# Hybrid decoder layer on one Trainium2 core: high and low inputs of three block products side by side in one moving operand of 512 columns

## The chip, the core and the metric

The kernel runs on one core of a Trainium2 chip. The metric is the device time of one execution in microseconds, and lower is better. Before the change three runs took between 2731.87 and 2732.51 us, with a median of 2732.09 us.

## The reference

The reference is one decoder layer over 512 tokens of width 2048 in float32: a wide input projection, dilated window attention, a state-space branch, a gated merge, and a SwiGLU feed-forward network with 5632 hidden features. What matters here are two pairs of matrix products on the normalised activations `h`, with both weights cut into tiles:

```
q, k, v, u, gate_a, gate_s = jnp.split(h @ w_in, IN_SPLITS, axis=-1)
merged = jax.nn.sigmoid(gate_a) * attn_branch + jax.nn.sigmoid(gate_s) * ssm_branch
...
f = (jax.nn.silu(h @ w_ffn_gate) * (h @ w_ffn_up)) @ w_ffn_down
```

The two gate columns of `h @ w_in`, and `h @ w_ffn_gate` with `h @ w_ffn_up`, are what the kernel computes in "units".

## The kernel before, in words

**Split precision.** TensorE reads operands in the type F32R here. Each float32 operand is therefore kept as two F32R tensors, a rounded high part and the low rest. A product of a weight tile and an input tile is three matmuls into the same PSUM area: high weight by high input, high weight by low input, low weight by high input. ScalarE (ACT) makes the high part of a weight (`operand_hi`, line 620, one instruction over 128x1024), and VectorE (DVE) subtracts it from the float32 weight to get the low part (`operand_lo`, line 625).

**A unit.** A unit makes 256 output features by 512 tokens over a contraction of 2048. It cuts this in two along each of the three sides and takes seven block products in place of eight, p = 0 to 6, at the price of sums of blocks. The weights' sums are made by DVE in `block_sum` (lines 1964 to 1973, four per unit). The inputs' sums were made once, ahead of all units: they lie in `gs_hi` and `gs_lo` for the gates and in `s_hi` and `s_lo` for the feed-forward network, and the plain inputs lie in `a_hi` and `a_lo`. One product is 8 steps k (of 128 of the contraction) with 3 matmuls each, each with a weight tile of 128x128 and 256 moving columns (`unit_product`, lines 663, 665 and 666), so 24 matmuls a product and 168 a unit. There are 14 units for the gates (the table `MIX`) and 40 for the feed-forward network (`FFN`; its first 512 of 5632 features are made otherwise), 54 in all. They run back to back: while one unit is multiplied, the next one's operands are made, in four slots (`ph.slot`), so an operand's slot comes free when the product four before it has ended.

**Banks.** A unit uses half the PSUM, four banks X, Y, Z and W of 512 columns, of which it fills the first 256. Products 0 and 5 go to X, 2 and 4 to Y, 1 to Z, 3 and 6 to W. ACT copies X after product 0 (`p1_copied`, lines 1446 and 1578). DVE makes `u2 = p1 + Y` after product 2 (lines 2017 and 2222) and `q = p1 + Y` after product 4 (2028 and 2231). The four quarters of the unit's output are then X itself after product 5 (ACT, `c11_read`), `q + W` after product 3 (DVE, c22, lines 2030 and 2235), `q + Z` (DVE, c12, lines 2037 and 2242), and `u2 + W` after product 6 (DVE, c21, lines 1977 and 2194). Product 4 waits for u2, product 5 for the copy of X, product 6 for c22.

**What sets the order.** Every engine's order is written out by hand, and semaphores tie them together. Step p of `mix_product` and `act_product`/`dve_product` names what ACT and DVE do beside product p: ACT makes the high operand of product p+3, DVE the low one of product p+2, and so on. DVE and ACT each work in order, so an instruction that waits holds all behind it. Once in two units DVE also multiplies the finished gates into the merge (lines 1985, 1988 and 1996: three instructions over 128x1024 in two `MIX` units) or the gate by the up projection (line 2201: one in two `FFN` units).

After the gate units the output projection `w_out` follows (`piece_t`, lines 547 to 549), after the feed-forward units the down projection (`piece_d`, lines 699 to 701); both use matmuls of 512 moving columns. Ahead of the gate units stands the projection of the state-space branch (`piece_f`, lines 440 to 444), also with 512.

Of the kernel before, what the change touches and what calls it, by code (L numbers as in the profile page):

```python
# [33 lines left out]
P = 128  # L34
# [66 lines left out]
def build(nc, A, out):  # L101
    ctx = ExitStack()
    with ctx:
# [9 lines left out]
        a_hi = at_kb("a_hi", 0, [P, KT, SEQ], F32R)  # L113
        a_lo = at_kb("a_lo", 32, [P, KT, SEQ], F32R)
# [73 lines left out]
        s_hi = at_kb("s_hi", 132, [P, 3, KT // 2, 2 * P], F32R)  # L188
        s_lo = at_kb("s_lo", 156, [P, 3, KT // 2, 2 * P], F32R)
# [19 lines left out]
        gs_hi = [at_kb(f"gs_hi{i}", kb, [P, KT // 2, 2 * P], F32R) for i, kb in enumerate((100, 116, 144))]  # L209
        gs_lo = [at_kb(f"gs_lo{i}", kb, [P, KT // 2, 2 * P], F32R) for i, kb in enumerate((108, 124, 152))]  # L210
# [17 lines left out]
        class Units:  # L228

            def __init__(self, first, g0, slot0, used, used_b, raws, hi, lo, t_sum, p1, u2, q, sums_hi, sums_lo):  # L230
# [3 lines left out]
                                         x[:, k2, quad[1]]] for x, sums in ((a_hi, sums_hi), (a_lo, sums_lo)))  # L234

# [14 lines left out]
        def two(t):  # L250
# [3 lines left out]
                    mix_t_sum, mix_p1, mix_u2, mix_q, [t[:, :, :] for t in gs_hi], [t[:, :, :] for t in gs_lo])  # L254
        FFN = Units(MIX_UNITS, 1, 2, (B_FF + 16) // 4 + MIX_UNITS // 2, MIX_UNITS // 2, (raw, raw_b),
                    two(w_hi) + two(w_hi_b), two(w_lo) + two(w_lo_b), t_sum, p1_s, u2_s, q_s,
                    [s_hi[:, i] for i in (2, 0, 1)], [s_lo[:, i] for i in (2, 0, 1)])
# [129 lines left out]
        c12_made = sem("c12_made")  # L387
# [240 lines left out]
        def unit_bank(j, name):  # L628
            return ps[:, 4 * ((j + 1) % 2) + "XZYW".index(name), 0:2 * P]

        def unit_product(pe, ph, g, j, p):
# [383 lines left out]
        def _(pe):  # L1015
# [79 lines left out]
            pe.wait_ge(c12_made, START + MIX_UNITS - 1)  # L1095
            pe.wait_ge(c21_made, START + MIX_UNITS - 1)
            for k in range(28):
                if k in (0, 1, 2, 4, 6, 7):
                    pe.wait_ge(mrg_lo, (0, 1, 2, 4, 6, 7).index(k) + 1)
                if k == 8:  # L1100
                    pe.wait_ge(m_made, 7)
                    pe.wait_ge(c11_read, START + MIX_UNITS)
                    pe.wait_ge(c12_made, START + MIX_UNITS)
# [161 lines left out]
        def _(act):  # L1265
# [168 lines left out]
            def mix_product(g, j, p, first, last):  # L1434
# [12 lines left out]
                if p == 5 and last:  # L1447
# [1131 lines left out]
```

## Time and profile before

| | |
|---|---|
| median of 3 runs | 2732.09 us |
| profiled execution, its own time | 2732.42 us |
| its span, first to last instruction | 2730.3 us |
| TensorE busy (PE) | 2708.3 us, 99% |
| VectorE busy (DVE) | 1481.0 us, 54% |
| ScalarE busy (ACT) | 958.7 us, 35% |
| mean granted TensorE clock | 0.999 |

The span is 2.1 us shorter than the execution's own time; what lies around it is not touched here. In the lists of instructions the first number is the start in us from the span's start, the second how long one took. Matmuls are pipelined: the time of one (0.28 us with 256 columns) is longer than the distance to the next, so TensorE's pace is read from the starts, not from the durations.

### The profile page before, as it was taken

How to read it: one execution, taken by the hardware profiler on the slowest of the kernel's cores; microseconds unless marked ns; L12 is line 12 of the kernel's file. 1: busy time of each engine (PE TensorE's matmuls, PEld its weight loads, DVE VectorE, ACT ScalarE, POOL GpSimd, SP SyncE). 2: the span in 40 equal slices, each digit the busy share in tenths (PEclk: the TensorE clock that was granted, in tenths of full speed). 3: DMA queues.
4: the chain of work that ended last, by engine and by line, in shares of the span. 5: the costliest groups of instructions: out<-in, count | busy, mean ns of one | idle time of the engine just before them, and what ended most of it. 6: DMA issues, size and time to landing. Idle time of an engine off the chain costs nothing.

```text
span 2730.3 us, 45218 instructions
## 1 busy us (share of the span) xinstructions
PE 2708.3 (99%) x17885; PEld 2456.9 (90%) x17885; DVE 1481.0 (54%) x1687; ACT 958.7 (35%) x1237; POOL 385.9 (14%) x610
## 2 busy tenths in 40 slices
PE   8999999999999999999999999999999999999998
PEld 7888888888888999988889999999999998888887
DVE  5332332242345788742667777777777763334334
ACT  5222322232333434432534344334343342323223
POOL 3978017761000000000000000000000000000000
PEclk9999999999999999999999999999999999999999
DMA  6443642336433443542434333343333345444443
GB/s 179 144 142 127 126 135 90 100 81 159 155 116 129 149 164 121 193 175 95 147 101 139 100 125 121 107 131 108 116 122 108 133 140 209 140 148 142 147 144 137
DMA packets 261523, 364.78 MB, mean 134 GB/s; under 512 B 23184, under 2 KB 212688, under 8 KB 259888
## 3 DMA queue, kind: packets, MB, share of 16 engines
q1 hardware_dynamic: 232520, 287.89, 32.8%
q0 software_dynamic: 11616, 57.09, 6.9%
q10 hardware_dynamic: 17288, 18.40, 2.0%
q8 instruction: 71, 1.16, 0.2%
q14 instruction: 28, 0.23, 0.0%
HBM read 320.41 MB, written 42.93 MB: 133 GB/s over the span
## 4 chain that ended last, share of the span: by engine, by line
PE 96%; DVE 2%; DMA 1%; issue 1%; ACT 0%; POOL 0%; SPq 0%; DVEq 0%
PE ps L666 13%; PE ps L665 13%; PE ps L663 13%; PE ps L440 8%; PE ps L442 8%; PE ps L444 8%; PE ps L701 6%; PE ps L699 6%; PE ps L700 6%; PE ps L548 2%; PE ps L549 2%; PE ps L547 2%; PE ps L528 2%; PE ps L532 2%; PE ps L530 2%
## 5 line engine op out<-in xcount | busy, mean ns | idle before, releaser
L428 DVE TENSOR_TENSOR w_lo<-raw,w_hi 128x1024 fp32r<-128x1024 f32 x176 | 234.8, 1334 | 509.2 <-ACT w_hi L424 508.8
L424 ACT ACTIVATE w_hi<-raw 128x1024 fp32r<-128x1024 f32 x176 | 186.4, 1059 | 547.7 <-PE ps L444 350.1
L440 PE MATMUL ps<-a_hi,w_hi 128*128 128x512 f32 x640 | 252.1, 394 | 0.0
L442 PE MATMUL ps<-a_lo,w_hi 128*128 128x512 f32 x640 | 249.3, 390 | 0.0
L444 PE MATMUL ps<-a_hi,w_lo 128*128 128x512 f32 x640 | 249.2, 389 | 0.0
L665 PE MATMUL ps<-a_lo,w_hi 128*128 128x256 f32 x872 | 246.8, 283 | 0.0
L666 PE MATMUL ps<-a_hi,w_lo 128*128 128x256 f32 x872 | 246.8, 283 | 0.0
L663 PE MATMUL ps<-a_hi,w_hi 128*128 128x256 f32 x872 | 246.8, 283 | 0.0
L676 DVE TENSOR_TENSOR f_lo<-f_raw,f_hi 128x512 fp32r<-128x512 f32 x84 | 58.2, 693 | 260.5 <-ACT f_hi L672 260.5
L665 PE MATMUL ps<-a_lo,w_hi_b 128*128 128x256 f32 x640 | 181.1, 283 | 0.0
L666 PE MATMUL ps<-a_hi,w_lo_b 128*128 128x256 f32 x640 | 181.1, 283 | 0.0
L663 PE MATMUL ps<-a_hi,w_hi_b 128*128 128x256 f32 x640 | 181.1, 283 | 0.0
L663 PEld LDWEIGHTS ps<-a_hi,w_hi 128*128 128x128 f32 x872 | 167.4, 192 | 0.0
L665 PEld LDWEIGHTS ps<-a_lo,w_hi 128*128 128x128 f32 x872 | 167.4, 192 | 0.0
L666 PEld LDWEIGHTS ps<-a_hi,w_lo 128*128 128x128 f32 x872 | 167.4, 192 | 0.0
L672 ACT ACTIVATE f_hi<-f_raw 128x512 fp32r<-128x512 f32 x84 | 53.0, 631 | 308.9 <-PE ps L701 308.9
L440 PEld LDWEIGHTS ps<-a_hi,w_hi 128*128 128x128 f32 x640 | 120.2, 188 | 27.6 <-issue 2.1
L620 ACT ACTIVATE w_hi<-raw 128x1024 fp32r<-128x1024 f32 x81 | 85.5, 1055 | 165.0 <-PE ps L666 76.9
L444 PEld LDWEIGHTS ps<-a_hi,w_lo 128*128 128x128 f32 x640 | 120.1, 188 | 25.3
L442 PEld LDWEIGHTS ps<-a_lo,w_hi 128*128 128x128 f32 x640 | 120.2, 188 | 23.9
L663 PE MATMUL ps<-s_hi,w_hi_b 128*128 128x256 f32 x480 | 135.8, 283 | 0.0
L665 PE MATMUL ps<-s_lo,w_hi_b 128*128 128x256 f32 x480 | 135.8, 283 | 0.0
(415 smaller groups left out, 7786.8 us busy)
## 6 DMA issues: line engine op xcount, KB each, us to landing
raw<-in_w_in SPq DMA_DIRECT2D x124, 512.0 KB, 3.6
raw<-in_w_ffn_gate SPq DMA_DIRECT2D x88, 512.0 KB, 4.5
raw<-in_w_ffn_down SPq DMA_DIRECT2D x88, 512.0 KB, 3.9
raw_b<-in_w_ffn_up SPq DMA_DIRECT2D x80, 512.0 KB, 5.6
f_raw<-f_d SPq DMA_DIRECT2D x88, 256.0 KB, 2.7
raw<-in_w_out SPq DMA_DIRECT2D x32, 512.0 KB, 3.8
mix_raw_b<-in_w_in SPq DMA_DIRECT2D x28, 512.0 KB, 5.1
f_d<-f_t ACTq DMA_DIRECT2D x22, 512.0 KB, 2.8
```

The costliest lines, as they stand in the source:

```text
L424: nc.scalar.activation(w_hi[:, m % 2, :], raw[:, m % 4, :], ACT.Copy).then_inc(hi_ready, 1)
L428: nc.vector.tensor_tensor(w_lo[:, m % 2, :], raw[:, m % 4, :], w_hi[:, m % 2, :].bitcast(F32), ALU.subtract).then_inc(lo_ready, 1)
L440: nc.tensor.matmul(o, wh[:, k, cols], x_hi[:, kt0 + k, :], start=first and k == 0, stop=False, skip_group_check=halves)
L442: nc.tensor.matmul(o, wh[:, k, cols], x_lo[:, kt0 + k, :], start=False, stop=False, skip_group_check=halves)
L444: mm = nc.tensor.matmul(o, wl[:, k, cols], x_hi[:, kt0 + k, :], start=False, stop=last and k == 3, skip_group_check=halves)
L620: nc.scalar.activation(by_kt(ph.hi[ph.slot(j, i)]), operand(ph, j, i), ACT.Copy).then_inc(unit_hi, 1)
L663: nc.tensor.matmul(o, wh[:, k, :], ph.x_hi[p][:, k, :], start=p < 4 and k == 0, stop=False, skip_group_check=True)
L665: nc.tensor.matmul(o, wh[:, k, :], ph.x_lo[p][:, k, :], start=False, stop=False, skip_group_check=True)
L666: mm = nc.tensor.matmul(o, wl[:, k, :], ph.x_hi[p][:, k, :], start=False, stop=k == KT // 2 - 1, skip_group_check=True)
L699: nc.tensor.matmul(o, f_hi[n % 2][:, toks], wh[:, d, :], start=first, stop=False)
L700: nc.tensor.matmul(o, f_hi[n % 2][:, toks], wl[:, d, :], start=False, stop=False)
L701: mm = nc.tensor.matmul(o, f_lo[n % 2][:, toks], wh[:, d, :], start=False, stop=last)
```

## The change

For products 1, 3 and 6 the matmuls "high weight by high input" and "high weight by low input" become one matmul: the high and low inputs are laid side by side and given as one moving operand of 512 columns, and the two results fall into the two halves of the bank. The third matmul (low weight by high input, 256 columns) adds to the first half as before. The sums of inputs get a layout with high and low in one run of 512 (`gs_both`, `s_both`); product 6 reads plain inputs, so its operand is two runs of 256 out of `a_both`. Products 0, 2, 4 and 5 stay as they were.

The halves have to be added up. After product 3, ACT copies the second halves of Z and W (`zw_copied`, 128x512) into the output row, and DVE adds the first halves (`zw_made`, 128x512). After product 4, DVE adds q to both quarters in one instruction over 128x512, where before it made c22 and c12 in two of 128x256. c21 becomes two additions of 128x256, the second of which waits for the first (`c21_half`). Product 6 waits for `zw_made` in place of c22; the banks are ordered X, Y, Z, W, so that Z and W are neighbours.

```diff
@@ -110,8 +110,8 @@
-        a_hi = at_kb("a_hi", 0, [P, KT, SEQ], F32R)
-        a_lo = at_kb("a_lo", 32, [P, KT, SEQ], F32R)
+        a_both = at_kb("a_both", 0, [P, 2, KT, SEQ], F32R)
+        a_hi, a_lo = (a_both[:, i, :, :] for i in range(2))
@@ -185,8 +185,8 @@
-        s_hi = at_kb("s_hi", 132, [P, 3, KT // 2, 2 * P], F32R)
-        s_lo = at_kb("s_lo", 156, [P, 3, KT // 2, 2 * P], F32R)
+        s_both = at_kb("s_both", 132, [P, 3, KT // 2, 2, 2 * P], F32R)
+        s_hi, s_lo = (s_both[:, :, :, i, :] for i in range(2))
@@ -206,8 +206,8 @@
-        gs_hi = [at_kb(f"gs_hi{i}", kb, [P, KT // 2, 2 * P], F32R) for i, kb in enumerate((100, 116, 144))]
-        gs_lo = [at_kb(f"gs_lo{i}", kb, [P, KT // 2, 2 * P], F32R) for i, kb in enumerate((108, 124, 152))]
+        gs_both = [at_kb(f"gs_both{i}", kb, [P, KT // 2, 2, 2 * P], F32R) for i, kb in enumerate((100, 116, 144))]
+        gs_hi, gs_lo = ([t[:, :, i, :] for t in gs_both] for i in range(2))
@@ -227,11 +227,15 @@
                                          x[:, k2, quad[1]]] for x, sums in ((a_hi, sums_hi), (a_lo, sums_lo)))
+                self.x_both = {1: [sums_both[0][:, k] for k in range(KT // 2)],
+                               3: [sums_both[2][:, k] for k in range(KT // 2)],
+                               6: [a_both[:, :, KT // 2 + k, quad[1]] for k in range(KT // 2)]}
@@ -626,7 +634,26 @@
                                     ).then_inc(unit_lo, 1)
 
         def unit_bank(j, name):
-            return ps[:, 4 * ((j + 1) % 2) + "XZYW".index(name), 0:2 * P]
+            return ps[:, 4 * ((j + 1) % 2) + "XYZW".index(name), 0:2 * P]
+
+        def unit_bank_halves(j, name):
+
+            return ps[:, 4 * ((j + 1) % 2) + "XYZW".index(name), :].rearrange("p (a n) -> p a n", a=2)
+
+        def unit_bank_all(j, name):
+
+            return ps[:, 4 * ((j + 1) % 2) + "XYZW".index(name), :]
+
+        def unit_zw(j, half):
+
+            b = 4 * ((j + 1) % 2)
+            return ps[:, b + 2:b + 4, quad[half]]
+
+        def halves(row):
+            return row.rearrange("p (t n) -> p t n", t=2)
+
+        def both_halves(t):
+            return t.unsqueeze(1).broadcast_to([P, 2, 2 * P])
 
         def unit_product(pe, ph, g, j, p):
 
@@ -655,14 +682,20 @@
             if p == 5:
                 pe.wait_ge(p1_copied, u + START + 1)
             if p == 6:
-                pe.wait_ge(c22_made, u + START + 1)
+                pe.wait_ge(zw_made, u + START + 1)
             o = unit_bank(j, "XZYWYXW"[p])
             slot = ph.slot(j, p)
             wh, wl = by_kt(ph.hi[slot]), by_kt(ph.lo[slot])
+            wide = (unit_bank_halves if p == 6 else unit_bank_all)(j, "XZYWYXW"[p])
             for k in range(KT // 2):
-                nc.tensor.matmul(o, wh[:, k, :], ph.x_hi[p][:, k, :], start=p < 4 and k == 0, stop=False,
-                                 skip_group_check=True)
-                nc.tensor.matmul(o, wh[:, k, :], ph.x_lo[p][:, k, :], start=False, stop=False, skip_group_check=True)
+                if p in ph.x_both:
+                    nc.tensor.matmul(wide, wh[:, k, :], ph.x_both[p][k], start=p < 4 and k == 0, stop=False,
+                                     skip_group_check=True)
+                else:
+                    nc.tensor.matmul(o, wh[:, k, :], ph.x_hi[p][:, k, :], start=p < 4 and k == 0, stop=False,
+                                     skip_group_check=True)
+                    nc.tensor.matmul(o, wh[:, k, :], ph.x_lo[p][:, k, :], start=False, stop=False,
+                                     skip_group_check=True)
                 mm = nc.tensor.matmul(o, wl[:, k, :], ph.x_hi[p][:, k, :], start=False, stop=k == KT // 2 - 1,
                                       skip_group_check=True)
             mm.then_inc(product, 1)
@@ -1092,7 +1125,7 @@
             for j in range(2):
                 for p in range(7):
                     unit_product(pe, MIX, 3, j, p)
-            pe.wait_ge(c12_made, START + MIX_UNITS - 1)
+            pe.wait_ge(zw_made, START + MIX_UNITS - 1)
             pe.wait_ge(c21_made, START + MIX_UNITS - 1)
             for k in range(28):
                 if k in (0, 1, 2, 4, 6, 7):
...
@@ -1576,6 +1616,16 @@
                     act.wait_ge(product, PROD0 + FFN.times7(g, j) + 1)
                     act.wait_ge(q_made, START + u)
                     nc.scalar.activation(p1_s[:, :], unit_bank(j, "X"), ACT.Copy).then_inc(p1_copied, 1)
+                if p == 4:
+                    a = j // 2
+                    act.wait_ge(product, PROD0 + FFN.times7(g, j) + 4)
+                    if j % 2 == 0:
+                        act.wait_ge(f_made, START + 2 * g + a)
+                        row = f_sg[:, 1, :]
+                    else:
+                        act.wait_ge(f_stored[a], START + 16 * g)
+                        row = f_t[:, a, 1, :]
+                    nc.scalar.activation(halves(row), unit_zw(j, 1), ACT.Copy).then_inc(zw_copied, 1)
                 if p == 6:
                     a = j // 2
                     act.wait_ge(product, PROD0 + FFN.times7(g, j) + 6)
...
@@ -2187,11 +2243,17 @@
                     sum_split_lo(2)
 
             def unit_out(j, f, th):
-                return (f_t[:, j // 2] if j % 2 else f_sg[:, :])[:, f, quad[th]]
+                return unit_row(j, f)[:, quad[th]]
+
+            def unit_row(j, f):
+                return (f_t[:, j // 2] if j % 2 else f_sg[:, :])[:, f, :]
 
             def c21(g, j):
+                u, o = FFN.at(g, j), unit_out(j, 0, 1)
                 dve.wait_ge(product, PROD0 + FFN.times7(g, j) + 7)
-                tt(unit_out(j, 0, 1), u2_s[:, :], unit_bank(j, "W"), ALU.add).then_inc(c21_made, 1)
+                tt(o, u2_s[:, :], unit_bank(j, "W"), ALU.add).then_inc(c21_half, 1)
+                dve.wait_ge(c21_half, u + 1)
+                tt(o, o, unit_bank_halves(j, "W")[:, 1, :], ALU.add).then_inc(c21_made, 1)
 
             def gate_times_up(g, j):
                 u, a = FFN.at(g, j), j // 2
@@ -2224,22 +2286,25 @@
                     block_sum(FFN, g, j, 4)
                 if p == 4:
                     operand_lo(dve, FFN, g, j, 6)
+                    dve.wait_ge(product, PROD0 + FFN.times7(g, j) + 4)
+                    dve.wait_ge(zw_copied, u + 1)
+                    row = halves(unit_row(j, 1))
+                    tt(row, row, unit_zw(j, 0), ALU.add).then_inc(zw_made, 1)
                     if not end:
                         block_sum(FFN, ng, nj, 1)
                 if p == 5:
                     dve.wait_ge(product, PROD0 + FFN.times7(g, j) + 5)
                     tt(q_s[:, :], p1_s[:, :], unit_bank(j, "Y"), ALU.add).then_inc(q_made, 1)
                     dve.wait_ge(q_made, START + u + 1)
-                    if j % 2:
-                        dve.wait_ge(f_stored[j // 2], START + 16 * g)
-                    tt(unit_out(j, 1, 1), q_s[:, :], unit_bank(j, "W"), ALU.add).then_inc(c22_made, 1)
+                    dve.wait_ge(zw_made, START + u + 1)
+                    row = halves(unit_row(j, 1))
+                    tt(row, row, both_halves(q_s[:, :]), ALU.add).then_inc(c22_made, 1)
                     if not end:
                         operand_lo(dve, FFN, ng, nj, 0)
                         block_sum(FFN, ng, nj, 3)
                     else:
                         down_lo(dve, 0, 0)
                 if p == 6:
-                    tt(unit_out(j, 1, 0), q_s[:, :], unit_bank(j, "Z"), ALU.add).then_inc(c12_made, 1)
                     if not end:
                         operand_lo(dve, FFN, ng, nj, 1)
                         block_sum(FFN, ng, nj, 2)
```

The gate units get the same edits as the feed-forward ones (lines 1476 to 1487, 2025 to 2030 and 2072 to 2093 of the changed kernel), and the waits for `c12_made` elsewhere become waits for `zw_made` or `q_made`.

TensorE, last step of product 0 and start of product 1 of the first gate unit (`w_hi` and `w_lo` are weights, `gs_...` input sums), before:

```order
L663 MATMUL ps<-a_hi,w_hi 128x256
L665 MATMUL ps<-a_lo,w_hi 128x256
L666 MATMUL ps<-a_hi,w_lo 128x256
L634 REGISTER_ALU
L663 MATMUL ps<-gs_hi_154,w_hi 128x256
L665 MATMUL ps<-gs_lo_157,w_hi 128x256
L666 MATMUL ps<-gs_hi_154,w_lo 128x256
```

The same place in the changed kernel:

```order
L695 MATMUL ps<-a_both,w_hi 128x256
L697 MATMUL ps<-a_both,w_hi 128x256
L699 MATMUL ps<-a_both,w_lo 128x256
L661 REGISTER_ALU
L692 MATMUL ps<-gs_both_152,w_hi 128x512
L699 MATMUL ps<-gs_both_152,w_lo 128x256
L692 MATMUL ps<-gs_both_152,w_hi 128x512
```

Three matmuls of 256 columns have become one of 512 and one of 256; from then on they alternate through the product.

DVE, from product 2's end to product 0 of the next unit in a feed-forward unit (`raw` and `raw_b` are landed weights, `t_sum` one of their sums), before:

```order
L2222 TENSOR_TENSOR u_s<-p_s,ps 128x256
L625 TENSOR_TENSOR w_lo<-raw,w_hi 128x1024
L1973 TENSOR_TENSOR raw<-raw 128x8x128
L625 TENSOR_TENSOR w_lo_b<-raw,w_hi_b 128x1024
L1964 TENSOR_TENSOR t_sum<-raw_b 128x1024
L2231 TENSOR_TENSOR q_s<-p_s,ps 128x256
L2235 TENSOR_TENSOR f_sg<-q_s,ps 128x256
L625 TENSOR_TENSOR w_lo_b<-raw_b,w_hi_b 128x1024
L1967 TENSOR_TENSOR raw_b<-raw_b 128x8x128
L2242 TENSOR_TENSOR f_sg<-q_s,ps 128x256
L625 TENSOR_TENSOR w_lo<-raw_b,w_hi 128x1024
```

The same place now:

```order
L2284 TENSOR_TENSOR u_s<-p_s,ps 128x256
L633 TENSOR_TENSOR w_lo<-raw,w_hi 128x1024
L2023 TENSOR_TENSOR raw<-raw 128x8x128
L633 TENSOR_TENSOR w_lo_b<-raw,w_hi_b 128x1024
L2292 TENSOR_TENSOR f_sg<-f_sg,ps 128x512
L2014 TENSOR_TENSOR t_sum<-raw_b 128x1024
L2297 TENSOR_TENSOR q_s<-p_s,ps 128x256
L2301 TENSOR_TENSOR f_sg<-f_sg,q_s 128x512
L633 TENSOR_TENSOR w_lo_b<-raw_b,w_hi_b 128x1024
L2017 TENSOR_TENSOR raw_b<-raw_b 128x8x128
L633 TENSOR_TENSOR w_lo<-raw_b,w_hi 128x1024
```

An addition over 128x512 (line 2292, `zw_made`) stands ahead of `t_sum`, c22 has grown to 128x512 (line 2301), and c12 (line 2242 before) is gone.

## Rows read from the trace of the kernel before

**Rows 1.** The page: the span, and busy time by engine.

```profile
span 2730.3 us, 45218 instructions
PE 2708.3 (99%) x17885; PEld 2456.9 (90%) x17885; DVE 1481.0 (54%) x1687; ACT 958.7 (35%) x1237; POOL 385.9 (14%) x610
```

**Rows 2.** TensorE's longest wait of the whole span: us in total, times, longest.

```profile
PE ps L1019 <- DMA gain_rows<-in_norm_ffn_pre: 7.0, 1, 7.0
```

**Rows 3.** Stretches: busy (x) of PE, PEld, DVE, ACT, POOL (last: PE alone), clock, DMA.

```profile
860.00:1145.00 285.00, 285.00 (x2293) 281.30 (x2292) 225.52 (x238) 117.58 (x150) 11.64 (x22) 1.00 0.45 148
1450.00:1950.00 500.00, 500.00 (x4169) 500.00 (x4168) 374.69 (x409) 201.80 (x251) 0.00 (x0) 1.00 0.36 119
2300.00:2700.00 400.00, 400.00 (x1766) 1.00 0.43 144
```

**Rows 4.** Instructions in order of time, TensorE, as the gate units begin.

```profile
881.38 0.28 PE L663 MATMUL ps<-a_hi,w_hi 128*128 128x256 f32 x1
881.49 0.28 PE L665 MATMUL ps<-a_lo,w_hi 128*128 128x256 f32 x1
881.61 0.28 PE L666 MATMUL ps<-a_hi,w_lo 128*128 128x256 f32 x1
```

**Rows 5.** The same, as the down projection begins: first and sixth matmul of 512 columns.

```profile
2244.38 0.40 PE L699 MATMUL ps<-w_hi_b,f_hi 128*128 128x512 f32 x1
...
2245.54 0.39 PE L701 MATMUL ps<-w_hi_b,f_lo 128*128 128x512 f32 x1
```

**Rows 6.** DVE in a feed-forward and a gate stretch (groups; idle before them last).

```profile
L2222 DVE TENSOR_TENSOR u_s<-p_s,ps 128x256 f32<-128x256 f32 x40 | 16.9, 422 | 102.7 <-PE ps L666 102.7
L2017 DVE TENSOR_TENSOR mix_u<-mix_p,ps 128x256 f32<-128x256 f32 x14 | 5.9, 422 | 20.9 <-PE ps L666 20.9
```

**Rows 7.** DVE in order of time in a gate unit; idle before it in brackets.

```profile
930.53 0.42 DVE L2017 TENSOR_TENSOR mix_u<-mix_p,ps 128x256 f32<-128x256 f32 x1 [0.89 <-PE ps L666]
...
935.49 1.22 DVE L1964 TENSOR_TENSOR mix_t_sum<-mix_raw_b 128x1024 f32<-128x1024 f32 x1
936.62 0.41 DVE L2028 TENSOR_TENSOR mix_q<-mix_p,ps 128x256 f32<-128x256 f32 x1
937.07 0.42 DVE L2030 TENSOR_TENSOR sg<-mix_q,ps 128x256 f32<-128x256 f32 x1
937.41 1.22 DVE L625 TENSOR_TENSOR w_lo<-mix_raw_b,w_hi 128x1024 fp32r<-128x1024 f32 x1
...
943.49 1.23 DVE L625 TENSOR_TENSOR mix_lo_b<-mix_raw_b,mix_hi_b 128x1024 fp32r<-128x1024 f32 x1 [1.12 <-ACT mix_hi_b L620]
```

**Rows 8.** Groups of other lines: us busy, mean ns of one.

```profile
L2152 DVE TENSOR_TENSOR o_gain<-ps,gain_o 128x512 f32<-128x512 f32 x16 | 10.8, 688 | 5.2 <-ACT o_sq L1602 5.1
L1602 ACT ACTIVATE o_sq<-ps 128x512 f32<-128x512 f32 x16 | 9.6, 598 | 17.3 <-PE ps L720 17.2
```

**Rows 9.** ACT, then DVE, in order of time beside product 4 of a feed-forward unit.

```profile
1731.95 1.06 ACT L620 ACTIVATE w_hi_b<-raw 128x1024 fp32r<-128x1024 f32 x1 [4.71 <-PE ps L666]
1732.92 1.04 ACT L620 ACTIVATE w_hi_b<-raw_b 128x1024 fp32r<-128x1024 f32 x1
1733.04 1.22 DVE L625 TENSOR_TENSOR w_lo_b<-raw,w_hi_b 128x1024 fp32r<-128x1024 f32 x1 [1.20 <-ACT w_hi_b L620]
```

**Rows 10.** TensorE, the first matmul of products 0 and 2 in the next gate unit.

```profile
941.85 0.28 PE L663 MATMUL ps<-a_hi,w_hi 128*128 128x256 f32 x1
947.61 0.28 PE L663 MATMUL ps<-gs_hi,mix_hi_b 128*128 128x256 f32 x1
```

**Rows 11.** The stage after the gate units: TensorE's first matmul, DVE's operand for it.

```profile
1163.61 0.40 PE L547 MATMUL ps<-w_hi,a_hi 128*128 128x512 f32 x1
1162.10 1.23 DVE L428 TENSOR_TENSOR w_lo<-raw,w_hi 128x1024 fp32r<-128x1024 f32 x1 [0.21 <-ACT w_hi L424]
```

**Rows 12.** Attention scores: min/median/max ns of one matmul.

```profile
L916 PE MATMUL ps<-k_t,q_t x32: 590/593/595, 314.8 to 581.8; 128*128 128x512 f32 x32
```

**Rows 13.** The page, DMA issues: KB each, median us to landing.

```profile
f_d<-f_t ACTq DMA_DIRECT2D x22, 512.0 KB, 2.8
```

More of the change, by code:

```diff
@@ L228, in build, with __init__ @@
         class Units:
-            def __init__(self, first, g0, slot0, used, used_b, raws, hi, lo, t_sum, p1, u2, q, sums_hi, sums_lo):
+            def __init__(self, first, g0, slot0, used, used_b, raws, hi, lo, t_sum, p1, u2, q, sums_hi, sums_lo,
+                         sums_both):
                 self.first, self.g0, self.slot0, self.used, self.used_b = first, g0, slot0, used, used_b
@@ L386, in build @@
         c11_read = sem("c11_read")
-        c12_made = sem("c12_made")
+        zw_copied = sem("zw_copied")
+        zw_made = sem("zw_made")
+        c21_half = sem("c21_half")
         c21_made = sem("c21_made")
@@ L636, in unit_product @@
                 pe.wait_ge(c11_read, u + START - 1)
-                pe.wait_ge(c12_made, u + START - 1)
+                pe.wait_ge(zw_made, u + START - 1)
                 if ph is FFN and j == 1:
@@ L1102, in _ @@
                     pe.wait_ge(c11_read, START + MIX_UNITS)
-                    pe.wait_ge(c12_made, START + MIX_UNITS)
+                    pe.wait_ge(zw_made, START + MIX_UNITS)
                     pe.wait_ge(c21_made, START + MIX_UNITS)
@@ L1446, in mix_product @@
                     nc.scalar.activation(MIX.p1[:, :], unit_bank(j, "X"), ACT.Copy).then_inc(p1_copied, 1)
+                if p == 4:
+                    act.wait_ge(product, PROD0 + MIX.times7(g, j) + 4)
+                    if first and j == 0:
+                        act.wait_ge(gl_stored, 16 * 7)
+                    if j >= 2:
+                        act.wait_ge(m_made, 2 * g + 1)
+                    elif not (isinstance(g, int) and g == 0):
+                        act.wait_ge(m_made, 2 * g)
+                    nc.scalar.activation(halves(sg[j % 2][:, 1, :]), unit_zw(j, 1), ACT.Copy).then_inc(zw_copied, 1)
                 if p == 5 and last:
@@ L1764, in _ @@
                 dve.sem_inc(free, START)
-            for free in (p1_copied, u2_made, q_made, c11_read, c12_made, c21_made, c22_made):
+            for free in (p1_copied, u2_made, q_made, c11_read, zw_made, c21_made, c22_made):
                 dve.sem_inc(free, START)
@@ L2021, in mix_product @@
                     operand_lo(dve, MIX, g, j, 6)
+                    dve.wait_ge(product, PROD0 + MIX.times7(g, j) + 4)
+                    dve.wait_ge(zw_copied, u + 1)
+                    row = halves(sg[j % 2][:, 1, :])
+                    tt(row, row, unit_zw(j, 0), ALU.add).then_inc(zw_made, 1)
                     if not last:
@@ L2226, in dve_product @@
                     operand_lo(dve, FFN, g, j, 6)
+                    dve.wait_ge(product, PROD0 + FFN.times7(g, j) + 4)
+                    dve.wait_ge(zw_copied, u + 1)
+                    row = halves(unit_row(j, 1))
+                    tt(row, row, unit_zw(j, 0), ALU.add).then_inc(zw_made, 1)
                     if not end:
```

27 lines of the change are left out of this document (15 added, 12 removed).

## The prediction, made before the changed kernel had run

> **What bounds the kernel now.** Start with busy time by engine [rows 1]: TensorE works in 2708.3 of 2730.3 us, VectorE (DVE) in 54%. Then the waits [rows 2]: TensorE's longest one, 7.0 us, is at the very start, and in the stretches of the units it is busy all the time, 285.00 of 285.00 us and 500.00 of 500.00 us, at the full granted clock of 1.00, that is 2.4 GHz [rows 3]. So the time is the sum of the distances from one matmul to the next, and the durations must not be added, since matmuls overlap. The stretches give those distances: 500 us with 4169 matmuls of 256 columns is 0.1199 us each; 400 us with 1766 of 512 columns is 0.2265 us each [rows 3]. Between them 256 columns cost 0.1066 us, which is 2.4 columns a nanosecond, and 0.0133 us comes with every matmul and its weight load, whatever its width. The change goes for that part.
>
> **What TensorE loses and gains.** In products 1, 3 and 6 each of 8 steps has two matmuls of 256 columns replaced by one of 512, with the same weight tile. That is 2 x 0.1199 - 0.2265 = 0.0134 us a step. There are 14 + 40 = 54 units, with 3 products of 8 steps: 1296 steps, and 1296 x 0.0134 = 17.3 us. A fused product takes 8 x (0.2265 + 0.1199) = 2.77 us in place of 2.88, a unit 19.83 in place of 20.15.
>
> Those distances are of streams of one width, and now 512 and 256 alternate. Only the places where one stage hands over to the next show a change of width. After 512-column matmuls the first one of 256 columns is followed at 0.11 us, and two take 0.23 us [rows 4]: a narrow one may cost 0.115 rather than 0.120. After narrow ones, the first five distances of 512-column matmuls average (2245.54 - 2244.38) / 5 = 0.232 us [rows 5], so a wide one may cost 0.232. The pair of a step is then between 0.2265 + 0.115 = 0.3415 and 0.232 + 0.120 = 0.352, against 0.3598 before: a gain of 1296 x 0.0183 = 23.7 us, or of 10.1 us. I take 17.3, the value of the long streams: the two departures have opposite signs and about cancel in an alternating stream (0.115 + 0.232 = 0.347, against 0.346).
>
> The Trainium skill has another figure for the fixed part. Its page "TensorE: Matmul & The Clock Gate", section "Back-to-back issue gap", gives the spacing of an isolated warm matmul as its columns over 2.4 GHz and about 2.5 ns. By that a fused step gains 2.5 ns, an estimate of 3.2 us in all. The rows of this kernel show 13 ns at both widths, and the sum above goes by them.
>
> Product 6 alone has a moving operand of two runs of 256, 32 KB apart. No moving operand of this trace has two runs. From below nothing is gained by that; from above the nearest row is the slowest 512-column matmul, the attention scores at 593 ns against 390 for the others [rows 5, 12], 0.20 us more. I take zero, since the columns read and written are as many as in a single run; the upper end is a rival below.
>
> **What DVE and ACT get to do.** DVE's instructions overlap by some 0.08 us: 128x1024 costs 936.62 - 935.49 = 1.13 us, 128x256 costs 0.34 us, and one that needs its predecessor's result 0.45 us (q, then c22) [rows 7]. 128x512 takes 0.69 us [rows 8], so 0.60 in sequence. Per unit:
> - `zw_made`, 128x512 out of PSUM: +0.60.
> - c22 over 128x512 in place of 128x256: +0.26. c12 gone: -0.34.
> - c21's second addition, which waits for the first: 0.45 + 0.34 - 0.34 = +0.45.
> - DVE's wait for ACT's copy `zw_copied`. ACT makes the high parts of operand 6 and of the next operand 0 from 1731.95 and 1732.92; a third instruction would start at 1733.88, and takes 0.60 us [rows 8, 9]: done at 1734.48. DVE has done its low part by 1733.04 + 1.14 = 1734.18. Wait: 0.30.
>
> Together +1.27 us a unit. Upper end, with nothing overlapped: 0.69 + 0.35 - 0.34 + 0.52 + 0.60 (all of ACT's copy) = 1.82.
>
> What covers it is DVE's idle time ahead of u2, which is real waiting for TensorE, once a unit: 102.7 / 40 = 2.57 us in feed-forward units, 20.9 / 14 = 1.49 in gate units [rows 6]. The faster product stream takes 0.32 from that. Feed-forward: 2.25 us of cover for 1.27 (1.82 at worst), so DVE catches up in every unit and TensorE waits for nothing. Gates: 1.17 us of cover for 1.27. DVE falls behind by 0.10 a unit, 1.4 us over 14 units. Before TensorE feels this the lead of the operands must be used up: operand 0 is done at 938.63 and read at 941.85, operand 2 is done at 944.72 and read at 947.61 [rows 7, 10], 3.22 and 2.89 us. From the lead of operand 2 go the work now ahead of it (0.30 + 0.60 + 0.26 - 0.34 = 0.82), the earlier reading (0.32), and what the unit with only 0.89 us of idle time [rows 7] carries over, (1.27 + 0.32) - 0.89 = 0.70. Some 1.05 us are left for a lateness that reaches 1.4 in the last unit: at most 0.4 us of waiting. I cost it at nothing; at the upper end it is 14 x 0.65 - 1.05 = 8.0 us.
>
> ACT gains one copy of 0.60 us a unit and is busy 201.80 of 500.00 us [rows 3]. The copy stands in step 4, where ACT next waits for product 4's end; behind it is operand 1's high part, due only at the next unit's product 1. It now asks in step 4, not in step 6, for the output row to be free: f_t's store starts at least one unit earlier and lands in 2.8 us [rows 13]. Product 4's wait for u2 and product 6's for `zw_made` each have a whole product, 2.8 us, behind the event that starts the chain; `zw_made` has two. Where the gate units end, the next stage's first operand is ready at 1162.10 + 1.23 = 1163.33 for 1163.61 [rows 11]; product 6 ends 0.11 earlier relative to its start, so 0.17 is left. ACT is released for it by product 5's end, and DVE has lost c12 ahead of it. Cost zero, 0.3 us if that cover is gone. The down projection reads its banks in turn, c21's last: zero.
>
> **The sum.** The profiled execution took 2732.4 us (span 2730.3), 0.3 over the median of the three runs. 2732.4 - 17.3 = 2715.1; against the median 2714.8. I say 2715.0.
>
> **Rivals.**
> - *Widths alternate badly or well.* Ends above: 10.1 us of gain gives 2722.3, 23.7 gives 2708.7. For it: the unsteady distances at both handovers. Against: they even out within six matmuls. Chance 0.18 for landing more than 4 us from 2715, both sides together.
> - *DVE comes too late in the gate units.* The upper prices give 8.0 us of waiting, 2723.1. For: it has no reserve there. Against: every price used is of the same kind of instruction. It would decide from 1.17 us a unit on. Chance 0.08.
> - *The fixed part stays.* If alternating widths cost what the missing matmul gave back but for the few nanoseconds of a start, the gain is between none and 3 us: some 2729 to 2732. Against: 13 ns at both widths. The page named above would have it at its 3.2 us. Chance 0.06.
> - *Slower: product 6's two runs.* If TensorE fetches the operand of two runs at the pace of the score matmuls, 0.2265 + 0.20 = 0.43 us a step, 54 x 8 x 0.20 = 88 us are added: 2803. It turns the whole change into a loss from 3 x 0.0134 = 0.040 us more per step of product 6. For: no such operand has been seen here. Against: both runs are long, and 593 ns belongs to operands that are not F32R. Chance 0.04.
>
> My forecast itself, 2715 within 4 us, has 0.62; 0.02 is left for what I don't see. A measurement of this kernel can tell about 0.2%, 5.5 us, from no change. Faster by more than that takes in the forecast, the first two rivals: 0.88. Within it 0.07, slower 0.05. The range from 2708.5 to 2724.5 holds the forecast and the first two rivals.
>
> **What would show it.** TensorE with some 1296 fewer matmuls and busy 100% in the units; pairs at 0.346 us; unit after unit at 19.83 us; no wait of TensorE for `w_lo` or `mix_lo`; DVE's idle time ahead of u2 down to about 1 us in feed-forward and to about nothing in gate units. Wrong: a new wait of TensorE on a low operand, or distances in product 6 other than in 1 and 3.

## The result, and the profile after

The changed kernel takes 2723.7 us (median of 8 runs, 2723.32 to 2724.55) against 2732.64 us before (8 runs in the same series): 8.9 us less. The ratio is 0.9968, with a 95% interval of 0.9957 to 0.9979. The prediction said 2715.0, a gain of 17.3 us. The time lies within its range of 2708.5 to 2724.5, but the gain is half of what was forecast.

The profiled execution's page begins with the span and the busy time by engine:

```profile
span 2722.8 us, 42869 instructions
PE 2700.1 (99%) x16589; PEld 2388.1 (88%) x16589; DVE 1533.6 (56%) x1741; ACT 980.0 (36%) x1291; POOL 385.9 (14%) x610
```

TensorE has 16589 matmuls for 17885 [rows 1], which is the 1296 fused ones exactly. DVE has 53 us more to do, ACT 21. The two stretches of units, with the columns of [rows 3], are still without a gap:

```profile
1450.00:1950.00 500.00, 500.00 (x3603) 471.88 (x3602) 402.28 (x438) 211.94 (x277) 0.00 (x0) 1.00 0.36 118
860.00:1143.00 283.00, 283.00 (x1977) 264.48 (x1976) 235.35 (x249) 121.50 (x161) 11.66 (x22) 1.00 0.44 147
```

TensorE is busy 500.00 of 500.00 us at the full clock. A unit has 144 matmuls now, so it takes 144 x 500 / 3603 = 19.98 us. Before it was 168 x 500 / 4169 = 20.15 us, and 19.83 were forecast. (From the start of one unit to the start of the next it is 20.00 us now and 20.16 before.) So the gain fell short where no engine waits, in the distance from one matmul to the next. The instructions of TensorE in order of time (start, duration) show one fused product, number 1 or 3, from its first matmul to the first of the next product:

```profile
1699.64 0.28 PE L699 MATMUL ps<-a_both,w_lo 128*128 128x256 f32 x1
1699.76 0.40 PE L692 MATMUL ps<-s_both,w_hi_b 128*128 128x512 f32 x1
1700.00 0.28 PE L699 MATMUL ps<-s_both,w_lo_b 128*128 128x256 f32 x1
1700.11 0.40 PE L692 MATMUL ps<-s_both,w_hi_b 128*128 128x512 f32 x1
1700.36 0.28 PE L699 MATMUL ps<-s_both,w_lo_b 128*128 128x256 f32 x1
1700.47 0.40 PE L692 MATMUL ps<-s_both,w_hi_b 128*128 128x512 f32 x1
1700.71 0.28 PE L699 MATMUL ps<-s_both,w_lo_b 128*128 128x256 f32 x1
1700.82 0.40 PE L692 MATMUL ps<-s_both,w_hi_b 128*128 128x512 f32 x1
...
1702.47 0.28 PE L699 MATMUL ps<-s_both,w_lo_b 128*128 128x256 f32 x1
1702.60 0.28 PE L695 MATMUL ps<-s_both,w_hi_b 128*128 128x256 f32 x1
```

Three steps take 1700.82 - 1699.76 = 1.06 us, 0.3533 a step, where 0.3464 were forecast and 0.3598 stood before. The next three take the same. Averaged over the trace, a wide matmul is followed after 0.233, 0.241 and 0.236 us in turn. Taken over all 1296 steps, the wide distance is 0.2366 us and the narrow one 0.1174, which makes 0.3540. The product above takes 2.84 us, the mean of all is 2.832.

The added work of VectorE and ScalarE shows in these groups of DVE; the first two rows answer to [rows 6], idle time before the instruction stands last:

```profile
L2284 DVE TENSOR_TENSOR u_s<-p_s,ps 128x256 f32<-128x256 f32 x40 | 16.8, 421 | 47.2 <-PE ps L699 47.2
L2070 DVE TENSOR_TENSOR mix_u<-mix_p,ps 128x256 f32<-128x256 f32 x14 | 5.8, 418 | 3.1 <-PE ps L699 3.0
L2292 DVE TENSOR_TENSOR f_sg<-f_sg,ps 128x512 f32<-128x512 f32 x20 | 13.7, 687 | 4.9 <-ACT f_sg L1628 4.9
L2078 DVE TENSOR_TENSOR sg<-sg,ps 128x512 f32<-128x512 f32 x14 | 9.6, 686 | 3.3 <-ACT sg L1487 3.0 <-PE ps L699 0.3
```

DVE's idle time ahead of u2 went from 2.57 to 47.2 / 40 = 1.18 us in a feed-forward unit, and from 1.49 to 3.1 / 14 = 0.22 us in a gate unit. The wait for ACT's copy is 4.9 / 20 = 0.24 us. This is the forecast's picture: no wait of TensorE for an operand of a unit is listed, and no two starts in the units lie more than 0.241 us apart, which is a wide distance. But the mean of 0.22 us hides something. The first two gate units have 1.73 and 0.72 us of idle time ahead of u2; from the third on every other one has none, and the rest 0.28 at most.

### The profile page after: what moved, and what is told of

It reads as the page before. It is cut to its first block, busy times and chain, and to the rows that moved or that the text cites. A ratio compares the mean times of both kernels' runs of the same rounds, so it can differ in the third digit from the quotient of the medians.

```text
span 2722.8 us, 42869 instructions
## 1 busy us (share of the span) xinstructions
PE 2700.1 (99%) x16589; PEld 2388.1 (88%) x16589; DVE 1533.6 (56%) x1741; ACT 980.0 (36%) x1291; POOL 385.9 (14%) x610
## 4 chain that ended last, share of the span: by engine, by line
PE 96%; DVE 2%; issue 1%; ACT 1%; DMA 0%; POOL 0%; ACTq 0%; DVEq 0%
PE ps L699 13%; PE ps L692 11%; PE ps L448 8%; PE ps L452 8%; PE ps L450 8%; PE ps L697 8%; PE ps L695 8%; PE ps L732 6%; PE ps L733 6%; PE ps L734 6%; PE ps L556 2%; PE ps L557 2%; PE ps L555 2%; PE ps L536 2%; PE ps L540 2%; PE ps L538 2%
## 5 line engine op out<-in xcount | busy, mean ns | idle before, releaser
L448 PE MATMUL ps<-a_both,w_hi 128*128 128x512 f32 x640 | 252.1, 394 | 0.0
L450 PE MATMUL ps<-a_both,w_hi 128*128 128x512 f32 x640 | 249.3, 389 | 0.0
L452 PE MATMUL ps<-a_both,w_lo 128*128 128x512 f32 x640 | 249.2, 389 | 0.0
L699 PE MATMUL ps<-a_both,w_lo 128*128 128x256 f32 x872 | 246.2, 282 | 0.0
L697 PE MATMUL ps<-a_both,w_hi 128*128 128x256 f32 x656 | 185.6, 283 | 0.0
L695 PE MATMUL ps<-a_both,w_hi 128*128 128x256 f32 x656 | 185.5, 283 | 0.0
L699 PE MATMUL ps<-a_both,w_lo_b 128*128 128x256 f32 x640 | 180.7, 282 | 0.0
L699 PEld LDWEIGHTS ps<-a_both,w_lo 128*128 128x128 f32 x872 | 166.6, 191 | 0.0
L448 PEld LDWEIGHTS ps<-a_both,w_hi 128*128 128x128 f32 x640 | 120.2, 188 | 27.7 <-issue 2.1
L452 PEld LDWEIGHTS ps<-a_both,w_lo 128*128 128x128 f32 x640 | 120.1, 188 | 25.2
L450 PEld LDWEIGHTS ps<-a_both,w_hi 128*128 128x128 f32 x640 | 120.2, 188 | 23.9
L697 PE MATMUL ps<-a_both,w_hi_b 128*128 128x256 f32 x480 | 135.8, 283 | 0.0
L695 PE MATMUL ps<-a_both,w_hi_b 128*128 128x256 f32 x480 | 135.7, 283 | 0.0
L699 PE MATMUL ps<-s_both,w_lo 128*128 128x256 f32 x480 | 135.2, 282 | 0.0
L699 PE MATMUL ps<-s_both,w_lo_b 128*128 128x256 f32 x480 | 135.2, 282 | 0.0
```

The source lines that it names most:

```text
L448: nc.tensor.matmul(o, wh[:, k, cols], x_hi[:, kt0 + k, :], start=first and k == 0, stop=False, skip_group_check=halves)
L450: nc.tensor.matmul(o, wh[:, k, cols], x_lo[:, kt0 + k, :], start=False, stop=False, skip_group_check=halves)
L452: mm = nc.tensor.matmul(o, wl[:, k, cols], x_hi[:, kt0 + k, :], start=False, stop=last and k == 3, skip_group_check=halves)
L699: mm = nc.tensor.matmul(o, wl[:, k, :], ph.x_hi[p][:, k, :], start=False, stop=k == KT // 2 - 1, skip_group_check=True)
```

## The experiments

The question was why a step costs 0.3533 us. **Theory:** a matmul's distance depends on the widths of its neighbours, so alternating 512 and 256 is dearer than the long streams from which the forecast was made. **Rivals:** the place is slow (what is read, or the PSUM columns written), or a part of the shortfall is lateness of VectorE and ScalarE. An expectation's "theory" and "rival" are forms of these. All kernels start from the changed one, and `wide` is its fused matmul's output. Each series' own runs of before had medians between 2732.09 and 2732.80 us.

**e1, e12: all of the change but the fused matmul.**

```diff
-    nc.tensor.matmul(wide, wh[:, k, :], ph.x_both[p][k], start=p < 4 and k == 0, ...
+    nc.tensor.matmul(o, wh[:, k, :], ph.x_hi[p][:, k, :], start=p < 4 and k == 0, ...
+    nc.tensor.matmul(unit_bank_halves(...)[:, 1, :], wh[:, k, :], ph.x_lo[p][:, k, :],
+                     start=p < 4 and k == 0, ...        (e12: start=False)
```

> The change with the fused matmul split again into two of 256 columns that write the two halves of the bank; banks, copies and additions of the change stay. Theory (the shortfall is TensorE's pace where widths alternate): TensorE is back at 0.120 us a matmul and the time at that of before, 2732 to 2733 us. Rival (part of the shortfall is lateness of VectorE or ScalarE in their added work): the time lies above before by what is lost there, 2735 us or more, with a new wait of TensorE.

> As in e1 the fused matmul is split into two of 256 columns, but only the first of them begins the accumulation in its bank, the second one joins. In e1 both begin it; if a begin covers the whole bank, e1 lost the first step's high by high part of products 1 and 3. The times of TensorE can't depend on it: 2732.2 us again, so that all of the change's gain is the fused matmul's and all of its added work on VectorE and ScalarE is hidden. Rival: more than 2735 us.

In e1 the second half begins an accumulation of its own, by which the first step's high by high part of products 1 and 3 is left out; in e12 nothing is. Measured: e1 2732.18 us, ratio 0.9999 (0.9990 to 1.0008); e12 2732.23 us, ratio 0.9998 (0.9988 to 1.0007). In e12 the stretch from 1450 to 1950 us is that of before to the matmul:

```profile
1450.00:1950.00 500.00, 500.00 (x4169) 1.00 0.36 119
```

So copies, additions and new waits cost TensorE nothing here, and the 8.9 us are the fused matmul's alone. In the change TensorE is faster than in e12, by 0.16 us a unit, but there no start is late either, as said above. The rival of lateness falls.

**e3: the narrow matmul adds to the other half of the bank.**

```diff
+    if p in ph.x_both:
+        o = unit_bank_halves(j, "XZYWYXW"[p])[:, 1, :]
     mm = nc.tensor.matmul(o, wl[:, k, :], ph.x_hi[p][:, k, :], ...
```

> The narrow matmul of products 1, 3 and 6 adds to the second half of the bank in place of the first. Rival (the narrow matmul and the next wide one meet in the same PSUM columns and wait for each other): the wide distance changes by several ns, and 1296 of them move the time by 5 us or more, either way. Theory (the order of widths alone sets it): the same distances of 0.233, 0.241, 0.236 us and 2723.7 us.

Measured: 2723.09 us, ratio 0.9969 (0.9958 to 0.9980), with the same distances as in the change, 0.233, 0.241 and 0.236 us behind the wide ones. Which PSUM columns meet does not matter.

**e2, e4, e5, e7: the same matmuls in another order.** Within products 1, 3 and 6 only the order changes; in all four the operands, outputs and counts are those of the change. The runs of equal width are r = 8, 2 and 4 long:

```diff
+    for k0 in range(0, KT // 2, r):
+        for k in range(k0, k0 + r):
+            nc.tensor.matmul(wide, wh[:, k, :], ph.x_both[p][k], start=p < 4 and k == 0, ...
+        for k in range(k0, k0 + r):
+            mm = nc.tensor.matmul(o, wl[:, k, :], ph.x_hi[p][:, k, :], ...
```

e7 has the order W NN WW NN WW NN WW NN W (W wide, N narrow).

> The same matmuls as the change, but in products 1, 3 and 6 the eight wide ones come first and then the eight narrow ones, so the width changes once in a product and not at every matmul. Theory (each change of width costs, and long streams keep 0.2267 and 0.120 us): a product takes about 2.79 us in place of 2.83, and 162 of them give about 6.5 us: 2717 us. Rival (the wide matmul is slow in this place for what it reads and writes, whatever its neighbours): wide ones stay near 0.237 us and the time at 2723.7.

> Two wide matmuls, then two narrow ones, four times a product: half as many changes of width as in the change. Theory (a price per change of width): half of the 6.7 ns a step that the change pays over 0.3467 us comes back, 4.3 us: 2719.4 us. Other form of the theory (each entry into wide matmuls costs what the two handovers of the kernel before showed, some 20 ns, as soon as the run is long enough): no gain over the change, 2723 to 2725 us. Rival (place, not order): 2723.7.

> Four wide matmuls, then four narrow ones, twice a product. Theory, in the form that the runs so far leave: wide matmuls behind narrow ones start 0.233, 0.236, 0.228, 0.233 us apart before they reach 0.227, and the first narrow ones behind wide ones give back 0.113 and 0.119. A product is then 2 x (0.930 + 0.472) = 2.804 us, between that of runs of two (2.787) and the change's (2.832), and the time 2719.5 to 2720 us. Rival (only the number of changes of width counts): between runs of two and runs of eight, 2716.9 to 2718.3 us, with 2.79 us a product.

> Order of widths in products 1, 3 and 6: one wide, two narrow, then two wide and two narrow in turn, and one wide at the end. Eleven matmuls' order is that of runs of two; only the ends differ. Theory: the distances inside are those of runs of two, and the first wide one, alone, costs 0.233; the time is within 1.5 us of runs of two, 2717 us. Rival (a single wide matmul between narrow ones is what is dear, 0.241): two such places a product cost 0.01 us each, 3 us in all: 2720 us.

| order | time, us | ratio to before (95%) | one fused product, us |
|---|---|---|---|
| single, as in the change | 2723.70 | 0.9968 (0.9957 to 0.9979) | 2.832, and 0.005 less in each of the three narrow products behind |
| runs of 2 (e4) | 2716.98 | 0.9945 (0.9931 to 0.9959) | 2.787 |
| runs of 4 (e5) | 2720.04 | 0.9955 (0.9941 to 0.9969) | 2.807 |
| runs of 8 (e2) | 2718.29 | 0.9949 (0.9935 to 0.9962) | 2.793 |
| single ends (e7) | 2716.76 | 0.9942 (0.9929 to 0.9956) | 2.803, and 0.016 less in each of the three narrow products behind |

The product times are means of all starts in each trace; 8 x (0.2267 + 0.1200) = 2.774 us would be the steady paces. The profile of runs of two (e4), TensorE in order of time, with like matmuls merged:

```profile
1700.49 0.63 PE L693 MATMUL ps<-s_both,w_hi 128*128 128x512 f32 x2
1700.96 0.39 PE L696 MATMUL ps<-s_both,w_lo 128*128 128x256 f32 x2
1701.19 0.63 PE L693 MATMUL ps<-s_both,w_hi 128*128 128x512 f32 x2
1701.65 0.40 PE L696 MATMUL ps<-s_both,w_lo 128*128 128x256 f32 x2
1701.88 0.63 PE L693 MATMUL ps<-s_both,w_hi 128*128 128x512 f32 x2
...
1703.28 0.28 PE L700 MATMUL ps<-a_both,w_hi 128*128 128x256 f32 x1
```

Two wide ones take 0.47 us and the two narrow ones behind them 0.23, not 0.24: the four steps from 1700.49 to 1701.88 take 1.39 us, 0.348 a step. Runs of eight (e2) show one entry into wide matmuls only:

```profile
1703.55 2.00 PE L693 MATMUL ps<-s_both,w_hi 128*128 128x512 f32 x8
1705.39 1.11 PE L696 MATMUL ps<-s_both,w_lo 128*128 128x256 f32 x8
1706.35 0.28 PE L700 MATMUL ps<-a_both,w_hi 128*128 128x256 f32 x1
```

The eight wide ones take 1.84 us, 0.230 each, since the first five are slower, as in [rows 5]. The theory holds in that order alone moves the time, by up to 6.9 us. But the price is not one per change of width: e4 with eight changes a product is faster than e5 with four and than e2 with two. My expectations met e5, whose price was worked out from distances already seen, and missed e4 by 2.4 us and e2 by 1.3. The time of e7 was met too, but not for the reason given: behind its single first wide matmul the distances are 0.118, 0.121, 0.237 and 0.235 us, not those of runs of two, its product is 0.016 us dearer than e4's, and the narrow products behind give that back.

**e6: no change of width within a product.** The third matmul becomes wide too, by which the product of both low parts is added.

```diff
-    mm = nc.tensor.matmul(o, wl[:, k, :], ph.x_hi[p][:, k, :], ...
+    mm = nc.tensor.matmul(wide, wl[:, k, :], ph.x_both[p][k], ...
```

> In products 1, 3 and 6 the third matmul becomes wide as well: low weight by high and low input side by side, which adds the product of both low parts. No width changes within a product. Theory (a steady stream of wide matmuls keeps its 0.2267 us in this place too, in product 6 with its two runs as well): a product takes 3.65 us, 0.82 more than in the change, and 162 of them 132 us: about 2855 to 2857 us with the first six slower ones. Rival (the place makes wide matmuls slow, 0.237 us): 3.79 us a product, 2878 us.

Measured: 2856.23 us, ratio 1.0452 (1.0436 to 1.0468); a product takes 3.654 us. Inside it the wide matmuls keep their steady pace:

```profile
1699.62 0.39 PE L692 MATMUL ps<-s_both,w_hi 128*128 128x512 f32 x1
...
1700.98 0.39 PE L692 MATMUL ps<-s_both,w_hi 128*128 128x512 f32 x1
```

That is six distances in 1.36 us, 0.2267 each, with the fused matmul's operands and output of the change. Time and product are as expected. The rival of a slow place falls for good.

**e8, e9, e10, e11: other widths.** The second width is cut or widened, in the form

```diff
-    mm = nc.tensor.matmul(o, wl[:, k, :], ph.x_hi[p][:, k, :], ...
+    mm = nc.tensor.matmul(o[:, 0:n], wl[:, k, :], ph.x_hi[p][:, k, 0:n], ...
```

with n = 128 (e8) and 192 (e9), and with `wide[:, 0:384]` and `x_both[p][k][:, 0:384]` for products 1 and 3 in e10. In e11 the high weight's matmul has those 384 columns as well, in all steps but the first.

> The change with the narrow matmul of products 1, 3 and 6 cut to the first 128 of its 256 columns; the other 128 columns' part of low weight by high input is left out. It asks what a short matmul between wide ones costs. If columns and a fixed part add up: 53 ns less a step, 2723.7 - 1296 x 0.053 = 2655 us. If a weight load sets a floor under every matmul whatever stands before it (the 128-column matmuls of attention are 0.11 us apart): nearly nothing less, 2715 to 2724 us. If the excess of the alternating order also hangs on the narrow one's length, the pair is not 0.300 us but apart from that by several ns.

> The change with the narrow matmul of products 1, 3 and 6 cut to 192 of its 256 columns; the rest of low weight by high input is left out. Columns and a fixed part alone give 0.320 us a step. With 256 columns the alternating order takes 0.353 (0.007 over its sum of 0.347), with 128 it took 0.340 (0.047 over 0.293). If a weight load that a short matmul can't hide sets a floor of 0.113 us for the short one, a step takes 0.340 and a product 2.72 us; if the excess shrinks evenly with width, 0.320 + 0.027 = 0.347 and 2.77 us.

> The change with the third matmul of products 1 and 3 widened to 384 columns (half of low weight by low input comes in as well); product 6 as in the change. Widths still change at every matmul, 512 and 384. Theory, if any change of width has its price: more than 0.2267 + 0.1733 = 0.400 us a step, 3.20 us a product, by some 0.05 us a product as in the change. Rival (only a short matmul, whose time is near that of the weight load, makes the next one late): 3.20 us and no more than the 0.02 to 0.03 of the entry from narrow ones.

> In products 1 and 3 both matmuls of steps 1 to 7 have 384 columns: the same 768 columns a step as the change, divided evenly (of high weight by low input the last 128 columns are left out, of low weight by low input 128 come in). Step 0 has 512 and 384. If alternation of widths makes the excess: 7 x 0.3467 + 0.400 = 2.83 us a product in steady pace, with the entry 2.85. If the excess belongs to the amount of columns a step, 7 x 0.3533 + 0.400 = 2.87 or more.

Times: e8 2709.38 us (ratio 0.9914, 0.9899 to 0.9929), e9 2712.26 (0.9925, 0.9896 to 0.9953), e10 2773.07 (1.0147, 1.0118 to 1.0177), e11 2725.62 (0.9974, 0.9963 to 0.9985). (e9 and e10 have two runs each.) They compute different amounts, so the steps are what to compare. From e10, then from e11:

```profile
1703.50 0.40 PE L692 MATMUL ps<-s_both,w_hi_b 128*128 128x512 f32 x1
1703.74 0.34 PE L700 MATMUL ps<-s_both,w_lo_b 128*128 128x384 f32 x1
1703.91 0.40 PE L692 MATMUL ps<-s_both,w_hi_b 128*128 128x512 f32 x1
1704.15 0.34 PE L700 MATMUL ps<-s_both,w_lo_b 128*128 128x384 f32 x1
1704.33 0.40 PE L692 MATMUL ps<-s_both,w_hi_b 128*128 128x512 f32 x1
```

```profile
1706.50 0.33 PE L693 MATMUL ps<-s_both,w_hi 128*128 128x384 f32 x1
1706.67 0.33 PE L704 MATMUL ps<-s_both,w_lo 128*128 128x384 f32 x1
...
1708.23 0.28 PE L699 MATMUL ps<-a_both,w_hi 128*128 128x256 f32 x1
```

e11's last five steps take 1708.23 - 1706.50 = 1.73 us, 0.346 each: the same 768 columns as in a step of the change, evenly divided, and no excess. Its first five matmuls are slower, as the wide ones behind narrow ones are in e2, here by 0.033 us together. So its whole product takes 2.860 us, between the 2.85 and the 2.87 of the two expectations; the settled steps decide between them. e10's two steps take 0.83 us, 0.414, over the 0.400 of columns and fixed parts. A product takes 3.292 us, 0.09 over the sum of 3.20 where 0.05 were expected. The table gives the settled step of each trace against its sum of columns / 2.4 and 0.0133 us for each matmul:

| widths of a step | measured, us | sum, us | excess, us |
|---|---|---|---|
| 512, 512 (e6) | 0.4533 | 0.4533 | 0 |
| 512, 384 (e10) | 0.4133 | 0.4000 | 0.013 |
| 384, 384 (e11) | 0.3467 | 0.3467 | 0 |
| 512, 256 (the change) | 0.3533 | 0.3467 | 0.007 |
| 512, 192 (e9) | 0.3443 | 0.3200 | 0.024 |
| 512, 128 (e8) | 0.3400 | 0.2933 | 0.047 |

Once settled, equal widths have no excess, and unequal ones all have one. It is not only a matter of short matmuls: 384 columns take 0.173 us alone and still cost 0.013 beside 512. Below 256 columns little is gained any more: from 256 to 128 columns 0.053 us of streaming would be saved by the sum, and 0.013 is. In e8 the short one is followed after 0.06 us and the wide one only after 0.28. The weight loads (PEld), each for the next matmul, tell more. First e8, then the loads of e9:

```profile
1700.83 0.22 PE L700 MATMUL ps<-s_both,w_lo 128*128 128x128 f32 x1
1700.83 0.19 PEld L692 LDWEIGHTS ps<-s_both,w_hi 128*128 128x128 f32 x1
1700.89 0.44 PE L692 MATMUL ps<-s_both,w_hi 128*128 128x512 f32 x1
1700.94 0.19 PEld L700 LDWEIGHTS ps<-s_both,w_lo 128*128 128x128 f32 x1
1701.17 0.22 PE L700 MATMUL ps<-s_both,w_lo 128*128 128x128 f32 x1
1701.17 0.19 PEld L695 LDWEIGHTS ps<-a_both,w_hi 128*128 128x128 f32 x1
```

```profile
1700.96 0.19 PEld L692 LDWEIGHTS ps<-s_both,w_hi 128*128 128x128 f32 x1
1701.07 0.19 PEld L700 LDWEIGHTS ps<-s_both,w_lo 128*128 128x128 f32 x1
1701.30 0.19 PEld L692 LDWEIGHTS ps<-s_both,w_hi 128*128 128x128 f32 x1
```

In the change, the load for the next matmul starts 2 to 5 ns behind a matmul's start. Here the one that follows a wide matmul's recorded start comes 0.05 us behind it in e8 and 0.02 in e9, as if the wide one really began only then. In both runs this load stands 0.108 us behind the load before it, with 128 as with 192 columns, and mostly 0.232 to 0.243 ahead of the next. So the short matmul's place in the step is 0.108 us at either width, and what differs between e8 and e9 (0.3400 and 0.3443) lies in the wide one's place. In the units of e8 and e9 no two loads start closer than that. That the load is what holds the wide matmul up is a reading of these rows, and no run tests it alone. By the steps alone e9 would have decided nothing, since 0.3443 stands between its expectations of 0.340 and 0.347. e8's expectations missed: 2655 us by the sum and 2715 or more by a floor, against 2709.4.

e8 and e9 show one thing more. Their first gate units take some 19.70 and 19.76 us, but from the eighth or ninth on they take up to 20.22 and 20.05. VectorE is late there, as the longest such place in e8 shows:

```profile
1059.33 0.22 PE L700 MATMUL ps<-a_both,mix_lo_b 128*128 128x128 f32 x1
1059.91 0.35 PE L695 MATMUL ps<-a_both,mix_hi_b 128*128 128x256 f32 x1 [0.35 <-DVE mix_lo_b L633]
```

Over the 14 gate units that is 1.7 us in e8 and 1.0 in e9; the 40 feed-forward units stay at 19.70 and 19.76.

## Why the prediction was right or wrong

- **What bounds the kernel: right.** TensorE's distances set the time, before and after.
- **The price of a step: wrong, and here the forecast failed.** The step is the sentence "I take 17.3, the value of the long streams: the two departures have opposite signs and about cancel in an alternating stream". The departures at the handovers [rows 4, 5] were real, but they don't cancel. A wide matmul between narrow ones averages 0.2366 us, not 0.2265, and a narrow one 0.1174, not 0.1199. By the starts in both traces a fused product takes 2.832 us where 2.880 stood, 0.0060 us a step instead of the 0.0134 forecast, so 1296 steps give 7.8 us. Some 5 ns for each narrow product behind a fused one (most of it where its third and fourth matmuls are followed after 0.117 and 0.118), 54 x 3 x 0.005 = 0.8 us, make it 8.6 of the 8.9 measured. Even the forecast's lower end, 10.1 us, was a little too high. It took the mean of the first five wide distances behind narrow ones, 0.232; in the alternating stream the distances of 0.233, 0.241 and 0.236 repeat to the product's end.
- **First rival, "widths alternate badly": this is what happened,** 2722.3 us against 2723.7, with a chance of 0.18 for both its sides. The profile of before already had the row that spoke for it, and the forecast gave more weight to streams that the new code does not contain. The measured time lies inside the range by 0.8 us only.
- **The fixed part stays: wrong as a rival.** The gain is 8.9 us, and e11 and e6 show where widths are equal that 13 ns come with every matmul and so leave with it. The page "TensorE: Matmul & The Clock Gate" of the Trainium skill, section "Back-to-back issue gap", gives about 2.5 ns for an isolated warm matmul. The traces here do not agree: they show 13.3 ns at 256, 384 and 512 columns.
- **Two runs in product 6: costs nothing, as taken.** Product 6 takes 2.832 us, as products 1 and 3 do, and in e6 all three take 3.654.
- **VectorE and ScalarE: right in that TensorE does not wait, but nearer the edge than it looks.** 1.39 us of idle time were used up in a feed-forward unit (2.57 - 1.18) where 1.27 and the quicker products' share of 0.32 were forecast (that share came out at 0.16), and 1.27 in a gate unit. The wait for ACT's copy was 0.24 us against 0.30. e12 and the starts of the change show that nothing of it reaches TensorE. The rival of a late DVE did not come about in the change. It did in e8 and e9, where units are faster. The forecast worked with 0.89 us of idle time in a poor gate unit before; the ninth had only 0.38:

```profile
1051.58 0.42 DVE L2017 TENSOR_TENSOR mix_u<-mix_p,ps 128x256 f32<-128x256 f32 x1 [0.38 <-PE ps L666]
```

**The better version** is e4 or e7: the same instructions with two wide matmuls and two narrow ones in turn, 2717.0 and 2716.8 us, some 15 us below before and 7 below the change. The two can't be told apart. They keep most of the forecast's gain of 17.3 us. Their gate units take 19.88 us without a late start, but from the third gate unit on DVE's idle time ahead of u2 is 0.03 us or nothing. So they have hardly a reserve there, and a still faster TensorE would be held up in the gate units, as e8 and e9 show.

**What stays open** is what in TensorE makes the excess. The runs show that it depends on the widths and their order, and not on the PSUM columns (e3), on where the moving operand lies (product 6 against 1 and 3) or on other engines (e12). The floor for short matmuls points to weight loads. It does not explain 512 beside 384 or 256, nor why runs of two are cheaper than runs of four. No run here took a weight load away.

## What to carry to other kernels

Where TensorE is the bound, fusing two matmuls that share a weight tile can save the fixed part of one, here 13 ns, of which the alternating order took 7 away again. But take the price of the new stream from rows where widths change, not from streams of one width. If widths must differ, try their order as well: it is free, and here pairs of equal width gave back 6.7 to 6.9 of the 8.4 us that were missing. Two departures of opposite sign, each read where the width changes once, are no ground for taking the middle: a stream in which it changes at every matmul can be dearer than either row.

## What the runs showed of the hardware

- A matmul of a 128x128 weight tile with 512 (e6), 384 (e11) or 256 (before) moving F32R columns, in a steady stream of one width at a granted clock of 1.00, is followed after 0.2267, 0.1733 and 0.1200 us: columns / 2.4 ns and 13.3 ns.
- Mixed widths in turn cost more than that sum, by 0.007 to 0.047 us a pair, in a pattern that repeats every three pairs in the change (1.06 us).
- Where 512-column matmuls alternate with ones of 128 (e8) or 192 columns (e9), no two weight loads of the units start less than 0.108 us apart, at both widths alike.
- Beginning an accumulation in one half of a PSUM bank also resets what the other half holds: in e1, where both halves begin, the output is off by a relative error of 0.46, which fits the loss of the first step's part; in e12, where the second half only joins, it is right, so its columns start clean.
- A moving operand of two runs of 256 columns, 32 KB apart, is as fast as a single run: 2.832 us a product for both in the change, 3.654 in e6.
